# Order of gate and up products in a SwiGLU feed-forward block: three gate groups then three up groups, or the two alternating per token tile

### What does this kernel compute?

```python
def swiglu_ffn(x, w_gate, w_up, w_down):
    return (jax.nn.silu(x @ w_gate) * (x @ w_up)) @ w_down

h = swiglu_ffn(rms_norm(x, norm_pre[i, 0]), ffn_w_gate[i, 0], ffn_w_up[i, 0], ffn_w_down[i, 0])
x = x + 0.5 * rms_norm(h, norm_post[i, 0])
```

### Which lines change?

On TensorE the six groups of a chunk run as gate 0, up 0, gate 1, up 1, gate 2, up 2, with gate groups always in bank 6 and up groups always in bank 7. The last gate group is thus the fifth of the six and not the third. VectorE takes two up products ahead of the two splits of down weights, and the third after them. In the first chunk of a block `lo_h(0)` comes behind the first two products, and in the last chunk the first part of `hi_h` and `lo_h` and its transfers come before weights.

```diff
@@ SyncE, last chunk
-                            load_down(2 * c)
                             move(c, 0, 1, moved_in)
+                            load_down(2 * c)
                             load_down(2 * c + 1)
@@ ScalarE
-                        act.activation(rows_g[:, t, :], banks[6 + t % 2][:, :], ACT.Silu).then_inc(rows_silu, 1)
+                        act.activation(rows_g[:, t, :], banks[6][:, :], ACT.Silu).then_inc(rows_silu, 1)
...
                         round_chunk(at + 5)
-                        round_chunk(at + 6)
                         if c < FC - 1:
+                            round_chunk(at + 6)
                             round_chunk(at + 7)
                             hi_h(c)
...
                         else:
                             hi_h(c, 0, 1)
+                            round_chunk(at + 6)
                             last = ALL * f + NT * c
@@ VectorE
-                        gated_rows(b, c, t, banks[7 - t % 2])
+                        gated_rows(b, c, t, banks[7])
...
-                    lo_h(0)
                     for c in range(1, FC):
                         at = n0 + gate_chunk(c)
+                        up_product(c, 0)
+                        up_product(c, 1)
+                        if c == 1:
+                            lo_h(0)
                         split_chunk(at + 4)
-                        up_product(c, 0)
                         split_chunk(at + 5)
-                        up_product(c, 1)
                         up_product(c, 2)
...
                         else:
+                            lo_h(c, 0, 1)
                             split_chunk(at + 6)
-                            lo_h(c, 0, 1)
                             split_chunk(at + 7)
@@ TensorE
                     for c in range(1, FC):
                         for t in range(NT):
-                            if t < 2 and c > 1:
-                                pe.wait_ge(rows_prod, ALL * f + NT * (c - 1) + t + 2)
-                            if t == 2:
-                                pe.wait_ge(rows_silu, ALL * f + NT * c + 1)
-                            rows_group(b, n0 + gate_chunk(c), t, banks[6 + t % 2][:, :], fresh=False).then_inc(g_mm, 1)
-                        for t in range(NT):
-                            if t < 2:
-                                pe.wait_ge(rows_silu, ALL * f + NT * c + t + 2)
-                            else:
-                                pe.wait_ge(rows_prod, ALL * f + NT * c + 1)
-                            rows_group(b, n0 + gate_chunk(c) + 2, t, banks[7 - t % 2][:, :], fresh=False).then_inc(u_mm, 1)
+                            if t > 0 or c > 1:
+                                pe.wait_ge(rows_silu, ALL * f + NT * c + t)
+                            rows_group(b, n0 + gate_chunk(c), t, banks[6][:, :], fresh=False).then_inc(g_mm, 1)
+                            if t > 0 or c > 1:
+                                pe.wait_ge(rows_prod, ALL * f + NT * c + t)
+                            rows_group(b, n0 + gate_chunk(c) + 2, t, banks[7][:, :], fresh=False).then_inc(u_mm, 1)
```

More of the change, by code:

```diff
@@ L443, in _ @@
                         else:
+                            move(c, 0, 1, moved_in)
                             load_down(2 * c)
-                            move(c, 0, 1, moved_in)
                             load_down(2 * c + 1)
```

### What does the profiler show before the change?

One profiled execution on the slowest core, in us unless ns is written; L12 is line 12 of the kernel. 1 busy time (PEld: TensorE's weight loads), 2 busy tenths in 40 slices (PEclk: granted clock), 3 DMA queues, 4 the chain that ended last, 5 costly groups with the idle time before them and its releaser, 6 DMA issues.

```text
span 2084.2 us, 23626 instructions
## 1 busy us (share of the span) xinstructions
PE 2074.9 (100%) x9688; PEld 1738.4 (83%) x9688; DVE 965.1 (46%) x984; ACT 711.9 (34%) x790; POOL 156.6 (8%) x159
## 2 busy tenths in 40 slices
PE   9999999999999999999999999999999999999998
PEld 7888888898788888888888888888999888888887
DVE  6433344636654444436443343465644464433334
ACT  5322322454333322224322233343333343322232
POOL 0000000002200000000000000010544400000000
PEclk9999999999999999999999999999999999999999
DMA  6554444464445444435444444444434335444442
GB/s 206 170 174 136 136 138 156 125 196 147 146 123 191 136 145 151 155 121 162 140 161 140 142 159 153 157 144 153 164 119 134 136 105 168 148 150 161 137 136 86
DMA packets 188608, 307.90 MB, mean 148 GB/s; under 512 B 16419, under 2 KB 88355, under 8 KB 188374
## 3 DMA queue, kind: packets, MB, share of 16 engines
q1 hardware_dynamic: 181926, 291.68, 42.6%
q0 software_dynamic: 4016, 13.67, 2.1%
q10 hardware_dynamic: 2560, 1.05, 0.2%
HBM read 273.31 MB, written 7.86 MB: 135 GB/s over the span
## 4 chain that ended last, share of the span: by engine, by line
PE 98%; DMA 1%; issue 1%; POOL 0%; DVE 0%; ACT 0%; DVEq 0%; POOLq 0%; ACTq 0%
PE bank L1407 19%; PE bank L1406 19%; PE bank L1405 19%; PE bank L1466 10%; PE bank L1467 10%; PE bank L1468 10%; PE bank L1456 2%; PE bank L1458 2%; PE bank L1457 2%; PE bank L1704 1%; PE bank L1390 1%; DMA gla_state_sample<-s_sb 1%; PE bank L1417 0%; PE bank L1555 0%; PE bank L1556 0%
## 5 line engine op out<-in xcount | busy, mean ns | idle before, releaser
L828 DVE TENSOR_TENSOR wlo_sb<-raw_sb,whi_sb 128x2048 fp32r<-128x2048 f32 x243 | 550.6, 2276 | 530.4 <-ACT whi_sb L505 530.3
L1405 PE MATMUL bank<-whi_sb,xhi_sb 128*128 128x512 f32 x1704 | 663.8, 390 | 0.0
L1407 PE MATMUL bank<-whi_sb,xlo_sb 128*128 128x512 f32 x1704 | 663.0, 389 | 0.0
L1406 PE MATMUL bank<-wlo_sb,xhi_sb 128*128 128x512 f32 x1704 | 662.9, 389 | 0.0
L505 ACT ACTIVATE whi_sb<-raw_sb 128x2048 fp32r<-128x2048 f32 x243 | 456.7, 1905 | 542.2 <-PE bank L1407 355.4
L1407 PEld LDWEIGHTS bank<-whi_sb,xlo_sb 128*128 128x128 f32 x1704 | 319.9, 188 | 66.3
L1406 PEld LDWEIGHTS bank<-wlo_sb,xhi_sb 128*128 128x128 f32 x1704 | 319.9, 188 | 66.0
L1405 PEld LDWEIGHTS bank<-whi_sb,xhi_sb 128*128 128x128 f32 x1704 | 319.9, 188 | 66.0
L1466 PE MATMUL bank<-whi_sb,hhi_sb 128*128 128x512 f32 x768 | 299.0, 389 | 0.0
L1468 PE MATMUL bank<-whi_sb,hlo_sb 128*128 128x512 f32 x768 | 298.8, 389 | 0.0
L1467 PE MATMUL bank<-wlo_sb,hhi_sb 128*128 128x512 f32 x768 | 298.8, 389 | 0.0
(11 more groups left out here) (167 smaller groups left out, 1423.6 us busy)
## 6 DMA issues: line engine op xcount, KB each, us to landing
raw_sb<-ffn_w_up SPq DMA_DIRECT2D x64, 1024.0 KB, 5.6
raw_sb<-ffn_w_down SPq DMA_DIRECT2D x64, 1024.0 KB, 4.9
raw_sb<-ffn_w_gate SPq DMA_DIRECT2D x62, 1024.0 KB, 5.3
raw_sb<-sgu_w_in SPq DMA_DIRECT2D x24, 1024.0 KB, 5.0
moved_sb<-turned_sb SPq DMA_DIRECT2D x448, 48.0 KB, 2.0
raw_sb<-sgu_w_out SPq DMA_DIRECT2D x12, 1024.0 KB, 4.9
raw_sb<-gla_w_in SPq DMA_DIRECT2D x11, 1024.0 KB, 5.2
raw_sb<-gla_w_out SPq DMA_DIRECT2D x4, 1024.0 KB, 5.6
```

The costliest lines, as they stand in the source:

```text
L828: dve.tensor_tensor(wlo[:, n % NSLOT, filled(n)], raw[:, n % NRAW, filled(n)], whi[:, n % NSLOT, filled(n)].bitcast(F32), ALU.subtract).th ...
L1405: pe.matmul(out, xhi[:, k, tokens(t)], w_hi_part, start=k == 0, stop=False)
L1406: pe.matmul(out, xhi[:, k, tokens(t)], w_lo_part, start=False, stop=False)
L1407: mm = pe.matmul(out, xlo[:, k, tokens(t)], w_hi_part, start=False, stop=k == DK - 1)
```

### How fast was the old version?

| what | value |
|---|---|
| time, median of 3 | 2086.33 us (2086.09 to 2086.54) |
| the profiled execution's own time, span | 2086.31 us, 2084.2 us |
| granted TensorE clock, mean | 1.0 |
| TensorE (PE) busy | 2074.9 us, 100% |
| VectorE (DVE) busy | 965.1 us, 46% |
| ScalarE (ACT) busy | 711.9 us, 34% |
| share of the chain that ended last on PE | 98% |
| PE's waits for other engines, all of them | 2.0 us (L1500), 0.5 us (L1626), 0.4 us (L1390) |

### What did the forecast say?

TensorE was taken to bound the kernel, with only new waits able to move the end. Waits of 6 x 1.65 + 1.5 + 1.1 = 12.5 us a block, 50 us for four, gave 2136 us, range 2112 to 2158.

### Faster or slower?

The kernel now needs 3.4% more time.

The changed kernel took 2156.61 us (2153.95 to 2157.45, four runs) against 2086.34; the ratio is 1.0335, 95% interval 1.0323 to 1.0347. The profiled execution has a span of 2155.3 us, 71.1 more than before.

The account below looks back on a forecast made before the run.

Parts of the forecast that it names:

- no wait to lose: TensorE, whole kernel: its waits come to about 3 us, so a new order can remove nothing and only add waits.
- the up weights would come late: Chunks 2 to 7: refill series takes 23.1 to 23.7 us against 21.8, so the first up group waits 1.3 to 2.0 us.
- The wait before the first up group: TensorE, first up group of chunks 2 to 7: a wait of 1.3 to 2.0 us, summed as 6 x 1.65 a block.
- 0.4 us more in each second chunk: Up group following the first chunk's wait for down weights: some 0.4 us of further wait.
- the 21.8 us until the up weights are needed: Time from the last up group to the next up weights' need, 16.3 + 5.4 us; the need comes 10.9 us earlier.
- The wait in each block's first chunk: First chunk of each block: hi_h(0), 1.67 us, stands before the rounding of down weights; about 1.1 us of wait.
- The tail: Last chunk: ScalarE's eight issues, 5.30 us, start later, ahead of the last rounding; about 1.1 us.
- The strongest way to the other side: Transfer issue and up load about 2 us shorter, up weights just in time: 2087 us, no change; within 0.2% given 0.05.

### Why was the prediction right?

**What it stood on.** The prediction said that TensorE had no wait to lose, so the new order could only add some, and that the up weights would come late. Both held: the kernel before took 2086.3 us with under 3 us of waits for other engines, the changed one 2156.6 us (2136 was forecast, 2112 to 2158 the range), and 61.3 of its 71.1 us of added span are waits of TensorE for the lower halves of weights. The range held by 1.4 us only: the lower clock and the late matmuls behind the waits, some 9 us together, were in no term of the forecast.

**The main cause.** It is a series of steps in program order, started late and needed early, and its longest step is SyncE's issue of sixteen small transfers ahead of the up loads. Gate weights come free after the fifth group and not the third; two splits, the third up product, its transposition, the issue of sixteen small transfers by SyncE (10.2 to 11.7 us), the up load (5.2 to 5.6 us to landing as a rule), rounding (1.9 us) and split (2.3 us) follow one another, and the first up group now stands second in its chunk and not fourth. It waited 2.26 us on average in 24 chunks, 54.2 us in all. In every one of the 24 the first up load was issued 0.04 us after the last transfer, so that nothing but the queue held it. With eight of the sixteen transfers issued by GpSimd, and nothing else moved, the kernel took 2107.8 us and these waits were 7.7 us; with the transfers issued behind the up loads it took 2096.1 us. The late release of the gate slots alone, with the old order of groups, took 2102.1 us and had no wait at a gate or up group. So the late start hurts only together with the early need; the early need without the late start was not tried.

**Where the sum was short.** The new waits were forecast at 50 us in sum; the median moved by 70.3.

- The wait before the first up group was put at 1.65 us, with 0.4 us more in each second chunk 41 us in 24 places, and measured 54.2. The forecast added up the series and took off the 21.8 us until the up weights are needed. For the same issue time that sum holds where the up load landed as usual: an issue of 10.24 us gave 1.36 us of wait (1.3 forecast), one of 10.96 us gave 2.20 (2.0 forecast). But the term took 10.2 to 10.9 us for the issue; in the changed kernel it took 10.2 to 11.7, mean 10.8. Three of the 24 up loads also landed 0.4 to 1.1 us later than the median of 5.5 (one such chunk, with an issue of 10.24 us, waited 2.57). Four first up groups waited once more in the middle, 2.4 us in all, for the second up load.
- The granted clock was left out. It fell to the 1.2 GHz level for 3.41 us four times, each time after one of the new waits, of 2.1 to 3.5 us: 6 us. With the third product between the two splits, where the mean wait was 3.08 us, it fell sixteen times, 26 us by the same count; where the waits were gone it did not fall. A wait costs more than its length.
- Each wait also delays the one matmul behind it by some 0.09 us, 3 us in sum.

**The small terms.** The wait in each block's first chunk, where `hi_h(0)`, ScalarE's rounding of chunk 0's product, stands ahead of the rounding of down weights, was put at 1.1 us and was 1.19. With `hi_h(0)` put ahead of the third SiLU it vanished, though the kernel gained only 2.8 us (2153.9 us). The tail was put at 1.1 us and was 0.6; why was not followed up.

**The strongest way to the other side**, up weights coming just in time, needed 2 us less in the series than the rows had. Nothing in the change shortens it; the issue of the transfers even grew, from 10.5 us on average in these chunks to 10.8.

**What an experiment got wrong.** Taking the third product ahead of the second split was expected to start the transfers 1.5 us sooner and save 30 us; the kernel took 2193.3 us, 37 more than the changed one. SyncE had the second gate load ahead of the transfers, and that load waits for the buffer which the second split frees. VectorE's order was eased and SyncE's wait grew. Whether the series over the second gate load, which in the changed kernel landed after 7.3 to 9.0 us, would bind next if that were mended was not tried.

### What carries over to other kernels?

Reordering groups on a saturated engine changes two dates for every buffer, when it is freed and when its next content is needed; subtract the whole refill series, in the program order of every engine and queue that it crosses, from the time between them, and do so before looking at what the new order gains. Count the issue of small transfers as work of the engine that issues them, because all that stands behind them in its queue, large loads included, waits for the issue and not for the landing. An engine that was never idle has its full clock to lose too: price short waits at more than their length.

### What did the runs show of the hardware that was not expected?

- One transfer of 48 KB lands 2.0 us after its issue (median, kernel before), but sixteen in a row take SyncE 10.2 to 11.7 us. The Trainium skill, page "DMA: Bandwidth & Descriptors", section "Issuing engines are not separate DMA queues", says that starting transfers on several engines saves only the time of initiating them, "which is usually small relative to the DMA itself". The first half agrees with the run that issued eight from GpSimd: landing grew from 2.4 to 4.6 us, and the kernel still gained 49 us by the time of issue. The second does not hold here: one issue takes 0.6 to 0.7 us against 2.0 to 2.4 us to landing, and sixteen of them set when the up loads start.
- Eight transfers (of three tiles) took SyncE 5.3 to 7.5 us, 6.3 on average, while GpSimd issued the other eight; in the changed kernel's first block the last eight (of two tiles) took it 5.2 us while ScalarE issued eight. Why issue beside GpSimd is slower was not tried.
- The second of two gate loads issued 2.2 us apart, with transfers behind it, landed after 7.3 to 9.0 us in the 24 chunks of the changed kernel, against 5.0 to 5.5 us before, where the two were issued 4.3 us apart in most chunks and the transfers came later. Without transfers behind it, in the kernel that issues them behind the up loads, it still took 6.4 to 7.6 us; 4.3 us apart with transfers behind it, in the kernel with the third product between the splits, 5.7 to 6.7 us. So by these runs the other gate load close ahead costs it more than the transfers do.
- The clock did not fall after every wait of its size: after 2.95 us at 1249.8 it stayed full, after others of 2.1 and 2.3 us it halved. Which waits are hit was not settled.
